# An expert-weight load issued behind the first gather instead of behind the output projection

## The edit

The wait for `xs_full[0]` changes places with load 5. Load 5 now waits for it as well as for wo4, and loads 6 and later come behind load 5 as before. Nothing else is changed: the same loads, in the same order, into the same slots.

```diff
@@ -587,8 +587,8 @@
             sp.wait_ge(wo_half, NT)
             load_rows(4)
             sp.wait_ge(job_done, job("wo4") + 1)
+            sp.wait_ge(xs_full[0], 16)
             load_rows(5)
-            sp.wait_ge(xs_full[0], 16)
             load_rows(6)
             sp.wait_ge(x2c_ready, 2)
             load_rows(7)
```

## The computation

```python
x = x + gate1 * (concat(y_A, y_B) @ w_out)
h = RMSNorm(x) * (1 + scale2) + shift2
# expert choice, for latent (cap 64) and context (cap 16) tokens
probs = softmax(h @ w_router)
gates, idx = top_k(probs.T, cap)                  # per expert
xs = h[idx]                                       # the gather
a = silu(xs @ w_gate[e]) * (xs @ w_up[e])         # 1024 -> 1024, e = 0..15
y = (a @ w_down[e]) * gates
x = x + gate2 * zeros.at[idx].add(y)
```

## Baseline

| | before |
|---|---|
| time, median of 3 | 874.31 us (872.99 to 877.15) |
| profiled execution, its own time | 873.19 us |
| span in the profile | 871.5 us |
| PE busy | 840.9 us (96%) |
| DVE busy | 495.9 us (57%) |
| ACT / POOL busy | 234.0 us / 60.8 us |
| moved by DMA | 272.38 MB, mean 313 GB/s |
| 2 MB loads of w_gate, w_up, w_down | 95 whole ones, and one in four parts |

### Profiler output for the unedited kernel

One profiled execution on the slowest core, in us unless ns is written; L12 is line 12 of the kernel. 1 busy time (PEld: TensorE's weight loads), 2 busy tenths in 40 slices (PEclk: granted clock), 3 DMA queues, 4 the chain that ended last, 5 costly groups with the idle time before them and its releaser, 6 DMA issues.

```text
span 871.5 us, 14596 instructions
## 1 busy us (share of the span) xinstructions
PE 840.9 (96%) x6093; PEld 465.1 (53%) x6093; DVE 495.9 (57%) x1195; ACT 234.0 (27%) x455; POOL 60.8 (7%) x70
## 2 busy tenths in 40 slices
PE   6999999999999999999999999999999989998994
PEld 5798899899998876333333333333333323333321
DVE  3576553859445575576456465564655644654636
ACT  5557643562333325020111011011011011011014
POOL 1000000000000013011011011011001101000013
PEclk9999999999999999999999999999999999999998
DMA  9955715532328848999999999999999999999983
GB/s 328 294 200 188 249 56 180 175 129 97 110 89 344 316 151 320 373 396 413 386 389 419 394 388 410 409 390 402 410 392 391 421 385 404 409 387 409 426 340 136
DMA packets 50324, 272.38 MB, mean 313 GB/s; under 512 B 5226, under 2 KB 14542, under 8 KB 38100
## 3 DMA queue, kind: packets, MB, share of 16 engines
q1 hardware_dynamic: 45340, 255.15, 74.5%
q0 software_dynamic: 3248, 10.88, 4.9%
q10 hardware_dynamic: 1672, 5.43, 1.7%
HBM read 257.95 MB, written 13.57 MB: 312 GB/s over the span
## 4 chain that ended last, share of the span: by engine, by line
PE 79%; DMA 12%; DVE 5%; ACT 1%; issue 1%; SPq 1%; POOLq 0%; POOL 0%; DVEq 0%
PE pair L2331 21%; PE pair L1945 16%; PE pair L2308 11%; PE pair L2357 10%; DMA ring<-in_w_up 9%; PE pair L2366 5%; PE pair L2184 5%; PE pair L1885 2%; PE pair L1980 2%; DMA scale_b<-in_w_mod 2%; DMA p1w<-in_w_out 1%; PE pair L2112 1%; PE pair L2103 1%; PE pair L2093 1%; PE pair L1894 1%
## 5 line engine op out<-in xcount | busy, mean ns | idle before, releaser
L2331 PE MATMUL pair<-ring,xT 128*64 128x512 f32 x1024 | 226.3, 597 | 6.0 <-DMA ring<-in_w_up 5.7
L2331 PEld LDWEIGHTS pair<-ring,xT 128*64 128x64 f32 x1024 | 73.1, 138 | 148.9 <-issue 148.3
L2308 PE MATMUL pair<-ring,xT 128*32 128x512 f32 x1024 | 113.4, 594 | 0.9 <-DVE xT L1715 0.9
L2357 PE MATMUL pair<-ring,aT 128*64 128x512 f32 x512 | 113.4, 595 | 0.6 <-DVE aT L1720 0.6
L1114 ACT ACTIVATE xT<-xT,mod,scale 128x64 f32<-128x64 f32 x120 | 41.4, 427 | 217.0 <-DVE xT L1720 217.0
L1720 DVE STREAM_TRANSPOSE xT<-xs 32x256 f32<-32x256 f32 x180 | 78.3, 435 | 3.0
L1720 DVE STREAM_TRANSPOSE aT<-act_l 32x128 f32<-32x128 f32 x256 | 77.5, 303 | 4.1
L2357 PEld LDWEIGHTS pair<-ring,aT 128*64 128x64 f32 x512 | 35.8, 137 | 77.6 <-issue 77.6
L1945 PE MATMUL pair<-hT_hi,w_hi 128*128 128x320 f32 x320 | 75.9, 319 | 0.0
L2308 PEld LDWEIGHTS pair<-ring,xT 128*32 128x32 f32 x1024 | 31.9, 110 | 80.0 <-issue 80.0
L1754 DVE TENSOR_TENSOR act_l<-act_l,pair 128x512 f32<-128x512 f32 x16 | 11.0, 688 | 111.2 <-ACT act_l L1130 111.2
(11 more groups left out here) (305 smaller groups left out, 947.8 us busy)
## 6 DMA issues: line engine op xcount, KB each, us to landing
ring<-in_w_up SPq DMA_DIRECT2D x32, 2048.0 KB, 34.0
ring<-in_w_down SPq DMA_DIRECT2D x32, 2048.0 KB, 24.8
ring<-in_w_gate SPq DMA_DIRECT2D x31, 2048.0 KB, 30.4
p1w<-in_w_mod SPq DMA_DIRECT2D x8, 2048.0 KB, 8.0
p1w<-in_w_in SPq DMA_DIRECT2D x5, 2048.0 KB, 7.9
p1w<-in_w_mod SPq DMA_DIRECT2D x7, 1024.0 KB, 11.3
x_sb<-in_x_sample SPq DMA_DIRECT2D x8, 512.0 KB, 5.3
p1w<-in_w_out SPq DMA_DIRECT2D x2, 2048.0 KB, 8.1
```

Of the source, the lines that this page charges most:

```text
L2308: ins = mm(ctx_ps[32 * g:32 * g + 32, :], xt[:, 4 * half + j, CAP_L:96], w[:, j, n * 512:(n + 1) * 512], start=half == 0 and j == 0, stop= ...
L2331: ins = mm(ps[64 * n:64 * n + 64, :], xt[:, kk, 0:CAP_L], w[:, j, n * 512:(n + 1) * 512], start=kk == 0, stop=kk == KC - 1)
L2357: ins = mm(y_ps[0][r:r + 64, :], aT[:, j, 64 * fh:64 * fh + 64], wd[:, j, n * 512:(n + 1) * 512], start=fh == 0 and j == 0, stop=fh == 1 a ...
```

## Timing with the edit

Slower: a run takes 0.56% more time than it did.

| | before | after |
|---|---|---|
| time, median of 8 each | 874.9 us (871.39 to 877.15) | 879.34 us (877.15 to 881.94) |
| ratio | | 1.0056, 95% interval 1.0034 to 1.0077 |
| profiled execution, its own time | 873.19 us | 881.94 us |
| span in the profile | 871.5 us | 880.2 us |
| PE busy | 840.9 us | 845.1 us |

The kernel became slower: the ratio is 1.0056, and 4.4 us lie between the medians. The profiled execution of the kernel after is the slowest of its eight, so its span overstates the difference.

What follows compares the result with a forecast made beforehand. The weight stream was taken to bound the end: 5.2 us for load 5 less about 1.5 for the gather is 3.7 us; with slower matmuls, 874.3 + 3.9 = 878.2 us, range 873.5 to 882.0 us.

Steps and rivals of the forecast that it cites:

- the stream of weights binds in the end and lost DMA time is not given back: Expert stage: TensorE catches up with the weights, waiting three times, 5.7 us together; DMA time lost earlier lengthens such waits.
- two nearly equal limits: Expert stage, per expert: TensorE needs 31.5 us, six loads of 12.6 MB at 402 GB/s about 31.3 us.
- load 5's own lateness is harmless: Start of the expert stage: load 5 isn't late, since its matmuls start only after about 365 us.
- the gather's earlier landing gives back 1 to 2 us: Gather issued at 334.4 us: no longer sharing engines with load 5's tail, it gives back 1 to 2 us of 5.8.
- the few tenths for slower matmuls: Expert stage: matmuls after the longer waits run slower, adding a few tenths of a us to the delay.
- all of the delay shows as longer waits for up weights: Expert stage: all 3.7 us of stream delay reaches the end as longer waits; TensorE's own start hardly moves.
- The rival by which hidden slack in the ring absorbs the delay: Before the first weight wait: late-freed slots, not bandwidth, set most landings; time stays 874.5 us; within 0.5% had 0.52.

## Looking back

### Why the prediction was right, and where a step of it missed

The main cause: the change left the DMA engines without work for a while ahead of the expert stage, so that one load of 2.1 MB (5.2 us at 402 GB/s) moved into a stage whose DMA share is 1.01 until shortly before its end. Between 329 and 341 us the kernel moved 3.35 MB before and 1.26 MB after; the last load that TensorE waits for landed 4.7 us later; the median rose from 874.9 to 879.34 us. With 1.57 MB (3.9 us) of a later load left out, the changed kernel took 874.04 us beside 874.09 us for the kernel before, ratio 1.0003 (0.9974 to 1.0032), though TensorE's new wait in expert 0 was still there (2.8 us). With that wait removed and the stream left late, it took 878.75 us. So the time follows the late stream of weights and not TensorE's new wait.

The forecast was 878.2 us, 3.9 us more than before. The medians rose by 4.4 us, and the interval of the ratio, 1.0034 to 1.0077, is 3.0 to 6.7 us, so the run times alone do not tell its sum from a larger one; the traces do. Point by point:

- That the stream of weights binds in the end and lost DMA time is not given back: right. The delay at 341 us was still there at 800 us. The reason given, two nearly equal limits of 31.5 us for TensorE and 31.3 us for the loads of one expert, was misread: 402 GB/s is what all queues moved from 500 to 600 us, gathers and scatters of rows among them. In the kernel before, from 340 to 660 us, SyncE's queue alone moved 119.05 of 127.20 MB, which is 372 GB/s:

```profile
DMA packets 10587, 127.20 MB, mean 398 GB/s; under 512 B 1296, under 2 KB 1296, under 8 KB 3328
## 3 DMA queue, kind: packets, MB, share of 16 engines
q1 hardware_dynamic: 8274, 119.05, 91.4%
```

  At that rate 12.6 MB take 33.8 us, over 2 us more than TensorE needs. So TensorE catches up in every expert, and waits once the loads that are ahead of it are used up: first at about 698 us in the kernel before. This is why the stream decides the end.
- That load 5's own lateness is harmless: right. It landed 9.0 us after its issue at 338.4 us, long before its matmuls, which start after about 365 us.
- That the gather's earlier landing gives back 1 to 2 us: this term was mis-sized. The gather did land faster (4.0 instead of 5.8 us), and the next load was issued 1.4 us earlier. But by 341 us the changed kernel was short of 2.09 MB counted from 329 us, the whole load, and by 400 us of 2.06 MB; counted from the start of the span it was short of 1.90 MB by 400 us. Before, the context rows' write to HBM had kept the engines busy from about 340.3 us, so little of this time had been idle. The term was worth 0.1 us by the first count and 0.5 us by the second. The delay of the stream was thus 4.7 to 5.1 us, not 3.7. With the few tenths for slower matmuls this would be 4.9 to 5.3 us, on 874.9 us 879.8 to 880.2 us; measured were 879.34 us.
- That all of the delay shows as longer waits for up weights: wrong in its form. These waits were 5.7 us before and 5.3 us after. TensorE had already been set back in expert 0, by a wait of 3.4 us and by a granted clock of 0.66 for 5 us after it (the two levels are 1.2 and 2.4 GHz, and the mean lies between). The prediction had not seen this wait. The write of the context rows to HBM, which the gather of expert 0's context rows reads, was ahead of the weights before (landed in 3.0 us) and behind them after (11.7 us). With weights held until that write had been issued, the wait of 3.4 us went, TensorE caught up with the weights about 95 us earlier than in the kernel before (first wait at 603 us instead of 698), the waits for up weights rose to 10.3 us, and the time was 878.75 us, ratio 1.0044 (1.0024 to 1.0064): the wait for the context rows and the waits for weights are two forms of one delay, and not added to each other. A few tenths of a per cent for the former are not excluded.
- The rival by which hidden slack in the ring absorbs the delay (874.5 us): refuted. The share stays at 1.0 from 341 us on, loads land up to 42 us after their issue, queued behind each other, and the landing was late by 4.7 us at the end.

The Trainium skill (DMA: Bandwidth & Descriptors, section Queues, rings and completion order) states that each DMA engine takes turns between the queues that have work, a packet at a time. The trace is in keeping with this: from 338 to 352 us of the changed kernel ScalarE's queue moved 188 packets with 0.70 MB, and SyncE's 273 packets with 4.15 MB, numbers of the same order with packets of very different size (3.7 and 15 KB). That fits a write of 512 KB that took 11.7 us beside the weights; no run here varies the size of the packets.

### What to carry to other kernels

Where a stage keeps the DMA engines full until its end, count the bytes they fail to move by some point early in it: in these kernels the bytes short by 400 us, over the rate of 402 GB/s, gave the delay at 800 us within 1.2 us, while the forecast from times of issue was 3 us too large in the kernel that held the weights longest. Take the rate of a queue from that queue's own bytes: from 340 to 660 us all queues together moved 398 GB/s, and the weights had 372 of it. A transfer that fits into a quiet stretch should stay there, even if it is needed much later and slows a short gather a little. And look at what else is issued beside the moved transfers: a small write that a gather depends on took 3.0 us ahead of 2 MB loads and 11.7 us behind them.

### What the runs showed that was not expected

- A hold of TensorE can cost through the ring, where few loads are queued. 4.7 us of extra matmuls in expert 0 raised the time by 2.8 us (ratio 1.003, 1.0008 to 1.0052), with a DMA share of 0.38 for 5 us, for want of free slots. The same hold in expert 6 left the share near 1.0 and the stream on time, at 799.43 us; but its time, 2.4 us more, ratio 1.0018 (0.9996 to 1.0041), decides neither for nor against it.
- A short wait of TensorE has two prices. At the same wait before expert 14's second half, 2.2 us in the changed kernel and 1.9 us with the weights held until the write had landed, the granted clock from 804 to 807 us was 0.61 in the one and 1.00 in the other, and the 32 matmuls behind it took 8.78 and 7.09 us. The length of the wait doesn't decide it: in one profile of the kernel before, a wait of 2.47 us was followed by the slow kind and one of 2.52 us by the fast kind.

```profile
700.05 8.58 PE pair L2331 x32
...
799.66 7.09 PE pair L2331 x32
```

  The Trainium skill (TensorE: Matmul & The Clock Gate, Part 1: The HAM clock gate) states that the number of slow matmuls at the start of a kernel differs from run to run of one kernel; no two profiles of one kernel here show that.
- Behind the last up products the profiled executions took 29.5 us (before) and 31.8 us (after). The seven traces fall into two groups: 31.4 to 32.0 us in the three whose last awaited up products took over 8.7 us, 28.2 to 29.7 us in the four where they took 7.09 us. Both the kernel before with TensorE held in expert 6 and two of the kernels with a late stream are in the first group. What links the two was not tested.
